# Gated recurrence, sample tokens: four heads stacked on the partitions, states as moving operand, updates in four row tiles

## The edit

The sample tokens of four heads (4 x 32) are stacked on the 128 partitions: ks, vs and KDs are side tiles of k, v and KD with the sample tokens of the heads beside each other, so that level products, transposes and the term of att come as two matmuls of 128x128 in place of eight small ones. For the term of the old states QD (128x32) becomes the weights and the states (128x512) the moving operand; the four heads of a group write four 32-partition strips of one bank. Each token then holds products with all eight samples' states: VectorE multiplies by a 0/1 mask, reduces over the samples, and an identity matmul adds the result to the output. The outer products use contraction 32 at partitions 0, 32, 64 and 96, into four banks. Scaling the states moves to GpSimd (even heads) and ScalarE (odd heads). All eight heads' states have a place of their own (heads 4 to 7 over the dead k and b), loaded in earlier phases, and the wait for the stores moves to the norm phase.

```diff
-    for n in range(2 * NS):
+    for n in range(P):
...
-        atts = sb("atts", [NS, HG * NS])
-
-        with Phase(nc, "dve pool cleared logged scanned later earlier exped q_factors k_factors products picked") as s:
+        att4 = sb("att4", [P, 2, P])
+        S0 = sb("S0", [P, 4, DB * P])
+        flat = lambda x: x[:, :, :].rearrange("p h t -> p (h t)")
+        state = lambda h: S0[:, h, :] if h < 4 else flat((k, b)[h // 2 - 2])[:, (h % 2) * DB * P:(h % 2 + 1) * DB * P]
+        four = lambda x, g: x[:, 4 * g:4 * g + 4, SEQ:N]
+        ks, vs, KDs = (sb(x, [P, HG, NS]) for x in ("ks", "vs", "KDs"))
+        side = lambda x, g: x[:, 4 * g:4 * g + 4, :].rearrange("p h t -> p (h t)")
+
+        with Phase(nc, "dve pool cleared beside logged scanned later earlier exped q_factors k_factors products picked") as s:
+            @s["block"].sync
+            def _(sp):
+                for h in range(4):
+                    sp.dma_start(state(h), dram["hgrn_s0"][0, :, h, :]).then_inc(ch.states_loaded[0], 16)
+
...
-                        out = atts[:, :].rearrange("p (h t) -> p h t", h=HG)
-                        m = ch.c(mask, NS)[:, 0:NS].bitcast(I32).unsqueeze(1).broadcast_to((NS, HG, NS))
-                        step(dve.copy_predicated(out, m, ch.bank[4][0:NS, 0:HG * NS].rearrange("p (h t) -> p h t", h=HG)))
+                        m = ch.c(mask).bitcast(I32).unsqueeze(1).broadcast_to((P, 2, P))
+                        step(dve.copy_predicated(att4[:, :, :], m, ch.bank[4][:, 0:2 * P].rearrange("p (g t) -> p g t", g=2)))
...
-                step(pool.memset(atts[:, :], 0.0))
+                step(pool.tensor_copy(ks[:, :, :], k[:, :, SEQ:N]))
+                step(pool.tensor_copy(vs[:, :, :], v[:, :, SEQ:N]))
+                pool.sem_inc(s["beside"], 1)
+                step(pool.memset(KDs[:, :, :], 0.0))
+                step(pool.memset(att4[:, :, :], 0.0))
                 pool.sem_inc(s["cleared"], 1)
...
-                        for h in range(HG):
-                            mm = pe.matmul(ch.bank[4][0:NS, h * NS:(h + 1) * NS], kk[:, h, SEQ:N], qq[:, h, SEQ:N],
-                                           start=True, stop=True)
+                        for g4 in range(2):
+                            mm = pe.matmul(ch.bank[4][:, g4 * P:(g4 + 1) * P], side(KDs if r else ks, g4), four(qq, g4), start=True, stop=True)
...
-                step(dve.tensor_tensor(KD[:, :, :], k[:, :, :], w[:, :, :], ALU.mult))
-
-        ktok, vtok = sb("ktok", [P, 3, D]), sb("vtok", [P, 3, D])
+                step(dve.tensor_tensor(KD[:, :, 0:SEQ], k[:, :, 0:SEQ], w[:, :, 0:SEQ], ALU.mult))
+                step(dve.tensor_tensor(KDs[:, :, :], k[:, :, SEQ:N], w[:, :, SEQ:N], ALU.mult))
+
+        ktok, vtok = sb("ktok", [P, NCH, D]), sb("vtok", [P, NCH, D])
+        tok4 = sb("tok4", [P, 4, P])
         with Phase(nc, "turned emptied") as s:
-            jobs = [(src, dst, c, half) for src, dst in ((KD, ktok), (v, vtok)) for c in range(3) for half in range(2)]
+            jobs = [(src, dst, c, half) for src, dst in ((KD, ktok), (v, vtok)) for c in range(NCH) for half in range(2)]
+
+            @s["block"].sync
+            def _(sp):
+                for h in range(4, HG):
+                    sp.dma_start(state(h), dram["hgrn_s0"][1, :, h - 4, :]).then_inc(ch.states_loaded[1], 16)
...
+                pe.wait_ge(s["emptied"], 1)
+                for j, src in enumerate((KDs, vs)):
+                    for g4 in range(2):
+                        mm = pe.transpose(ch.bank[0][:, (2 * j + g4) * P:(2 * j + g4 + 1) * P], side(src, g4), ch.c("ident"))
+                mm.then_inc(s["turned"], 1)
...
+                act.wait_ge(s["turned"], len(jobs) + 1)
+                act.activation(tok4[:, :, :].rearrange("p a d -> p (a d)"), ch.bank[0][:, :], ACT.Copy).then_inc(s["emptied"], 1)
+                act.wait_ge(s["emptied"], len(jobs) + 1)
...
+                for g4 in range(2):
+                    step(dve.tensor_tensor(vm[g4].rearrange("p (b v) -> p b v", b=DB), tok4[:, 2 + g4, :].unsqueeze(1).broadcast_to((P, DB, P)),
+                                           ch.c("batch").unsqueeze(2).broadcast_to((P, DB, P)), ALU.mult))
...
-        S0 = sb("S0", [P, 4, DB * P])
-        vm = [t[0:NS, :, :].rearrange("p h t -> p (h t)")[:, 0:DB * P] for t in (t1, t2)]
-        with Phase(nc, "loaded0 loaded1 loaded2 loaded3 prompt_stored stored masked o_done o_copied u_done added dve") as s:
-            loaded = (s["loaded0"], s["loaded1"], s["loaded2"], s["loaded3"])
-
+        spread = [flat(KD)[:, g4 * DB * P:(g4 + 1) * DB * P] for g4 in range(2)]
+        gathered = flat(KD)[:, 2 * DB * P:].rearrange("p (g d) -> p g d", g=2)
+        own = [slice(NS * j, NS * j + NS) for j in range(4)]
+        sets = [(g4, f) for g4 in range(2) for f in range(2)]
+        with Phase(nc, "wide_done gathered o_done o_copied u_done scaled_even scaled_odd added dve") as s:
             @s["block"].sync
             def _(sp):
-                for j in range(4):
-                    sp.dma_start(S0[:, j, :], dram["hgrn_s0"][0, :, j, :]).then_inc(loaded[j], 16)
-                sp.dma_start(dram["hgrn_p"], S1[:, :]).then_inc(s["prompt_stored"], 16)
+                sp.dma_start(dram["hgrn_p"], S1[:, :]).then_inc(ch.states_stored, 16)
                 for h in range(HG):
-                    sp.wait_ge(s["added"], 2 * (h + 1))
-                    sp.dma_start(dram["hgrn_s"][h // 4, :, h % 4, :], S0[:, h % 4, :]).then_inc(s["stored"], 16)
-                    if h < 4:
-                        sp.wait_ge(s["stored"], 16 * (h + 1))
-                        sp.dma_start(S0[:, h, :], dram["hgrn_s0"][1, :, h, :]).then_inc(loaded[h], 16)
-                sp.wait_ge(s["prompt_stored"], 16)
-                sp.wait_ge(s["stored"], 16 * HG)
+                    sp.wait_ge(s["added"], 8 * (h // 4) + 4 + h % 4 + 1)
+                    sp.dma_start(dram["hgrn_s"][h // 4, :, h % 4, :], state(h)).then_inc(ch.states_stored, 16)
+
+            @s["block"].tensor
+            def _(pe):
+                def update(n):
+                    g4, f = sets[n]
+                    for j in range(4):
+                        if n >= 2:
+                            pe.wait_ge(s["added"], 4 * (n - 2) + j + 1)
+                        pe.matmul(ch.bank[4 * ((n + 1) % 2) + j][:, :], tok4[own[j], g4, :], vm[g4][own[j], f * 512:(f + 1) * 512],
+                                  start=True, stop=True).then_inc(s["u_done"], 1)
+
+                for g4 in range(2):
+                    pe.wait_ge(ch.states_loaded[g4], 16 * 4)
+                    for f in range(2):
+                        for j in range(4):
+                            mm = pe.matmul(ch.bank[2 * g4 + f][own[j], :], QD[:, 4 * g4 + j, SEQ:N], state(4 * g4 + j)[:, f * 512:(f + 1) * 512],
+                                           start=True, stop=True)
+                    mm.then_inc(s["wide_done"], 1)
+                update(0)
+                pe.wait_ge(s["gathered"], 2)
+                for g4 in range(2):
+                    out = ch.bank[0][:, g4 * P:(g4 + 1) * P]
+                    pe.matmul(out, tok4[:, 2 + g4, :], att4[:, g4, :], start=True, stop=False)
+                    mm = pe.matmul(out, gathered[:, g4, :], ch.c("ident"), start=False, stop=True)
+                mm.then_inc(s["o_done"], 1)
+                pe.wait_ge(s["o_copied"], 1)
+                for n in range(1, len(sets)):
+                    update(n)
+
+            @s["block"].scalar
+            def _(act):
+                def scale(h):
+                    act.wait_ge(s["wide_done"], h // 4 + 1)
+                    for b_ in range(DB):
+                        part = state(h)[:, b_ * P:(b_ + 1) * P]
+                        ins = act.activation(part, part, ACT.Copy, scale=ebl[:, h, 2 + b_:3 + b_])
+                    ins.then_inc(s["scaled_odd"], 1)
+
+                scale(1)
+                act.wait_ge(s["o_done"], 1)
+                act.activation(o[:, :, SEQ:N], ch.bank[0][:, 0:HG * NS].rearrange("p (h t) -> p h t", h=HG), ACT.Copy).then_inc(s["o_copied"], 1)
+                for h in range(3, HG, 2):
+                    scale(h)
+                act.wait_ge(s["o_copied"], 1)
+
+            @s["block"].gpsimd
+            def _(pool):
+                for h in range(0, HG, 2):
+                    pool.wait_ge(s["wide_done"], h // 4 + 1)
+                    st = state(h).rearrange("p (b v) -> p b v", b=DB)
+                    pool.tensor_tensor(st, st, ebl[:, h, 2:].unsqueeze(2).broadcast_to((P, DB, P)), ALU.mult).then_inc(s["scaled_even"], 1)
 
             @s["block"].vector
             def _(dve):
                 step = Steps(dve, s["dve"])
-
...
-                    dve.wait_ge(s["u_done"], h + 1)
+                for g4 in range(2):
+                    dve.wait_ge(s["wide_done"], g4 + 1)
                     for f in range(2):
-                        part = S0[:, h % 4, f * 512:(f + 1) * 512]
...
```

(45 more changed lines are left out.)

## What the kernel has to compute

```python
def hgrn2_scan(S0, q, k, v, log_f):
    ...
    def step(S, inp):
        qc, kc, vc, gc = inp
        b = jnp.cumsum(gc, axis=2)
        o = jnp.einsum('bhtd,bhdv->bhtv', qc * jnp.exp(b), S)
        rel = b[:, :, :, None, :] - b[:, :, None, :, :]
        dec = jnp.where(tri, jnp.exp(jnp.where(tri, rel, 0.0)), 0.0)
        att = jnp.einsum('bhtd,bhtsd,bhsd->bhts', qc, dec, kc)
        o = o + jnp.einsum('bhts,bhsv->bhtv', att, vc)
        bl = b[:, :, -1:]
        S = jnp.exp(bl[:, :, 0])[..., None] * S + jnp.einsum('bhsd,bhsv->bhdv', kc * jnp.exp(bl - b), vc)
        return S, o
```

## The kernel as it stood

| | us |
|---|---|
| median of three runs | 2973.45 (2972.93 to 2973.86) |
| span of the profiled execution | 2970.3 |
| TensorE busy / VectorE busy / ScalarE busy / GpSimd busy | 2485.7 / 1526.9 / 1063.7 / 37.1 |

### Profiler output for the unedited kernel

How to read it: one execution, slowest core, us unless ns; L and a number is a source line. 1 busy time by engine, 2 the same in 40 slices (tenths; PEclk the granted TensorE clock), 3 DMA queues, 4 the chain that set the end, 5 groups by cost and what they waited for, 6 DMA issues and landing times. The chain is left out here.

```text
span 2970.3 us, 45276 instructions
## 1 busy us (share of the span) xinstructions
PE 2485.7 (84%) x17958; PEld 2220.2 (75%) x17958; DVE 1526.9 (51%) x2501; ACT 1063.7 (36%) x1922; POOL 37.1 (1%) x24
## 2 busy tenths in 40 slices
PE   6998677999694677869998944899989996678998
PEld 6886545999692676349997944599979885548998
DVE  3352644654564632776545463476453425635655
ACT  3221433543343222035434422165343213415543
POOL 0000000000000000000000040000000000000000
PEclk9798888999897877569999977599999897788999
DMA  6531553455241000024553401255535335263552
GB/s 229 189 89 49 199 176 130 161 164 165 83 131 50 5 2 33 15 75 157 165 168 115 149 0 34 87 167 164 165 119 194 125 108 173 78 204 126 164 167 90
DMA packets 108978, 361.07 MB, mean 122 GB/s; under 512 B 12773, under 2 KB 13669, under 8 KB 105189
## 3 DMA queue, kind: packets, MB, share of 16 engines
q1 hardware_dynamic: 106468, 354.02, 36.3%
q10 hardware_dynamic: 2304, 4.20, 0.4%
HBM read 346.20 MB, written 28.61 MB: 126 GB/s over the span
## 5 line engine op out<-in xcount | busy, mean ns | idle before, releaser
L301 PE MATMUL bank<-uh,parts 128*128 128x288 f32 x1856 | 554.4, 299 | 30.2 <-DVE ul L355 30.2
L593 DVE TENSOR_TENSOR parts<-ring,parts 128x1024 fp32r<-128x1024 f32 x328 | 401.0, 1225 | 338.9 <-ACT parts L523 338.9
L302 PE MATMUL bank<-ul,parts 128*128 128x288 f32 x1856 | 550.5, 297 | 0.0
L303 PE MATMUL bank<-uh,parts 128*128 128x288 f32 x1856 | 548.5, 296 | 0.0
L523 ACT ACTIVATE parts<-ring 128x1024 fp32r<-128x1024 f32 x328 | 345.8, 1058 | 496.9 <-issue 241.8
L301 PE MATMUL bank<-hidden_high,parts 128*128 128x288 f32 x1280 | 383.7, 300 | 34.2 <-DVE hidden_low L647 34.2
L302 PE MATMUL bank<-hidden_low,parts 128*128 128x288 f32 x1280 | 381.7, 298 | 0.0
L303 PE MATMUL bank<-hidden_high,parts 128*128 128x288 f32 x1280 | 380.2, 297 | 0.0
L301 PEld LDWEIGHTS bank<-uh,parts 128*128 128x128 f32 x1856 | 350.8, 189 | 31.9 <-DVE ul L355 31.5
L303 PEld LDWEIGHTS bank<-uh,parts 128*128 128x128 f32 x1856 | 352.4, 190 | 0.0
L302 PEld LDWEIGHTS bank<-ul,parts 128*128 128x128 f32 x1856 | 351.3, 189 | 0.4
(11 more groups left out here) (490 smaller groups left out, 3825.7 us busy)
## 6 DMA issues: line engine op xcount, KB each, us to landing
ring<-in_wts SPq DMA_DIRECT2D x428, 512.0 KB, 3.5
xp<-in_cmp SPq DMA_DIRECT2D x112, 256.0 KB, 3.0
raw<-in_slc SPq DMA_DIRECT2D x64, 256.0 KB, 3.6
shared<-in_slc SPq DMA_DIRECT2D x64, 256.0 KB, 3.4
out_win_out<-in_win SPq DMA_DIRECT2D x16, 1016.0 KB
raw<-in_winT SPq DMA_DIRECT2D x8, 1024.0 KB, 6.5
shared<-in_winT SPq DMA_DIRECT2D x8, 1024.0 KB, 6.6
w<-in_w SPq DMA_DIRECT2D x2, 2048.0 KB, 8.1
```

The source lines that it names most:

```text
L301: pe.matmul(out, wh, src_h(k), start=(start and k == 0), stop=False)
L302: pe.matmul(out, wh, src_l(k), start=False, stop=False)
L303: mm = pe.matmul(out, wl, src_h(k), start=False, stop=(stop and k == 7))
L593: dve.tensor_tensor(parts[:, n % NHIGH, 1, :], ring(ch, first + n), parts[:, n % NHIGH, 0, :].bitcast(F32), ALU.subtract).then_inc(s["spli ...
```

## Timing with the edit

The kernel now needs 1.5% less time.

The changed kernel takes 2929.05 us (2925.47 to 2930.05) against 2973.65 us (medians of four runs each), a ratio of 0.9845 (95% interval 0.9831 to 0.9859). The profiled execution spans 2923.6 us. From the first issue of the state phase to the first activation of the norm phase it was 69.05 us; now it is 25.21 us, 43.84 us less, and that is nearly all of the 44.60 us of the medians.

The account below looks back on a forecast made before the run. TensorE at half clock was taken to bound the 69 us sample phase; cut to about 24 us, it saves about 45, transposes give 2 more, masks cost 0.5, a split product 0.2: 2973.45 - 47, about 2926 us, range 2916 to 2942.

Parts of the forecast that it names:

- TensorE at half clock bounds the old phase: Sample phase, 69 us: TensorE sets the end, with outer products 26.4 us and state products 26.0 us, one after the other.
- Four strips overlap, 7 us for the state products at half clock: State products: 32 records in four overlapping strips, as in the attention layers, 0.21 us a record, 7 us in all.
- Row tiles mostly hidden behind VectorE: Outer products: 32 records, 7 us if four row tiles overlap, mostly hidden behind VectorE.
- The sum of the path, 24 us: State phase: products 7, mask and reduction 2.6, att and copy 1.5, head 3's scaling 2.2, additions 9; about 24 with barriers.
- head 3's scaling: On the state phase's path: scaling on ScalarE that waits for the copy of att's term, 2.2 us.
- the transposes: Outside the state phase: transposes and copies were to give back about 2 us more.
- the masks: Masks in the prompt's phase were to cost 0.5 us.
- the split product: A split product was to cost 0.2 us.
- The two other outcomes: Row tiles not overlapping: about 2939 us; neither strips nor row tiles overlapping: about 2978 us; chance of slower 0.02.
- the price of 0.94 us a record: TensorE's cost per outer-product record at half clock in the old kernel, used to price records without overlap.
- the 75 forecast: State phase without any overlap: 64 records, 60 us, plus exposed mask, reduction and scaling, 15 us: 75 us against 69.
- The sum to 2939: Without row-tile overlap, 28 records at 0.94 us stand on the path in place of the additions: about 2939 us.

## Afterwards

### Why the prediction was right, and where its reasons were not

**The main cause.** The state phase fell from 69.05 to 25.21 us because TensorE's matmuls no longer set its end: TensorE was busy 60.20 us in it and is busy 14.86 us now. With only the transfers moved out, the old matmuls kept the phase at 62.98 us, TensorE busy 60.17 us at a granted clock of 0.50. With the new matmuls, nothing overlapping and only 32 rows in use, the clock was 0.50 too and the phase 60.01 us. The same records over all 128 rows had a clock of 0.95 and a phase of 33.19 us. With the strips and row tiles it is 25.21 us. Taken in this order the 43.84 us are 6.1 from the transfers, 3.0 from the new order of work and the scaling on other engines, 26.8 from the clock that rose with full rows, and 8.0 from overlap.

The last two can stand in for each other, and the order decides their shares. The clock gives 26.8 us where nothing overlaps. Overlap at half clock throughout was not run; an estimate from the traces says that it would give nearly all of the 34.8 us alone. The changed kernel's first group of state products took 3.25 us at a clock of 0.52; at that rate the second is done at about 1853.4, before VectorE begins the mask of the second group at 1853.69. And with all state products put into one strip of 32 partitions, the last 24 row-tiled records ran at 0.50 throughout, while VectorE's last 13 additions took 7.87 us, as against 7.86. So the phase would be about 25 us at half clock too. What the runs show is that without both the phase is back at 60.01 us, that full rows without overlap bring it to 33.19, and both to 25.21.

That the clock depends on the rows was also seen from the other side: with 96 zero rows added to the old kernel's outer products, the transfers moved, it was at 0.98 to 1.00 for part of the phase, and 12.2 us were gone.

**TensorE at half clock bounds the old phase: right.** But the half clock was taken as a fixed condition. It came with the old matmuls: weights of 128x128 for only 4 moving columns, and outer products on 32 of 128 rows. Their records filled 60 of 63 us, and still the clock was 0.50. The zero rows show that the outer products had a part in it; no run changed the 4 columns alone. The Trainium skill, "TensorE: Matmul & The Clock Gate", section "What's actually happening", gives the same two levels, 1.2 and 2.4 GHz; the trace agrees, with records of 512 columns 0.85 us apart at a clock of 0.50 and 0.43 us apart at 1.00.

**Four strips overlap, 7 us for the state products at half clock: right in kind.** They took 5.2 us, the first group at a clock of 0.52 and the second at 1.00. Putting all in one strip made the phase 7.7 us longer.

**Row tiles mostly hidden behind VectorE: right.** With full 128-row products in their place the time was 2928.89 us against 2929.05, and the state phase 24.48 us against 25.21. The eight first records took 1.14 us in row tiles and 3.70 us without, both at full clock, 3.2 times. But the other 24 took 6.56 against 10.57 us, only 1.6 times: the row-tiled ones began at a clock of 0.50, and some waited for additions to free their banks. The Trainium skill, "TensorE: Matmul & The Clock Gate", section "Part 3: Packing small matmuls — row/col tiling", gives 3.07 times for four row tiles of 512 columns; the trace comes near it while the clock is full, with its 3.2.

**The sum of the path, 24 us: right by terms that offset each other.** That the total met the measured one so closely is in part luck. Measured against forecast: products ahead of VectorE's start 3.6 us against 7 (only the first group's stand there); mask and reduction 6.5 against 2.6, since both groups stand on the path and one reduction took 1.92 us; att and copy 2.5 against 1.5; head 3's scaling 2.4 against 2.2; additions 7.9 against 9; end of phase 2.4 against about 1.7 for barriers. Outside the phase, the transposes gave 1.6 us of the 2 forecast, the masks cost 0.8 against 0.5, and the split product 0.2 as forecast. Not counted were 0.6 us in the levels and 0.2 us in the norm phase. The stores of the states did end under the norm phase.

**The two other outcomes: wrong.** Without overlap of the row tiles 2939 us was forecast, with no overlap at all 2978 us, slower than before. The runs gave 2928.89 and 2934.94 us. The step that failed is the price of 0.94 us a record. It was read from records on 32 rows at half clock and carried over to records on 128 rows, which cost 0.43 us once the clock had risen. Even with 32 rows alone, nothing overlapping and the clock at 0.50 throughout, the phase was 60.01 us and not the 75 forecast, and the time 2964.34 us: a record cost 0.85 us, and mask, reduction and scaling, forecast as 15 us behind the records, ran beside them for the most part, since TensorE was busy for 57.45 of the 60.01 us. The sum to 2939 does not hold as written either: 28 records at 0.94 in place of additions of 9 us give about 2943; 2939 fits the 24 records that stand behind the copy.

**Open.** Overlap at half clock was not run, nor the 4 moving columns by themselves. Why the clock of the kernel with zero rows fell back between its faster rounds was not tried; nor was the share of the scaling on GpSimd and ScalarE measured by itself. The profiled spans differ by 46.7 us, about 2 us more than the medians, partly ahead of the mixer and behind it, where nothing was changed.

### What to carry to other kernels

When a TensorE stretch is full of records but its granted clock is 0.50, don't price new matmuls by the old records' durations: look first at how many rows the records use. In this kernel, filling all 128 rows in place of 32 took the clock from 0.50 to 0.95, and zero rows raised it for part of the time. Overlap by strips or row tiles pays only while TensorE still sets the end, so full clock and overlap can each leave little for the other. Measure an overlap by taking it away alone, look at the clock as you do, and take both away together before giving either one a share.

### What the runs showed of the hardware that was not expected

- A stream of records that fills TensorE can stay at half clock: 57.45 us busy of 60.00 us at 0.50 on 32 rows, against 0.95 for the same 72 records on 128 rows.
- Overlap can go with a lower clock: 24 row-tiled records began at 0.50 where the same number on 128 rows, one after the other, had 1.00 throughout. The fall came before these records, after TensorE had been idle for 3.85 us in place of 1.31 us, since the eight row-tiled records ahead took 1.14 us in place of 3.70. With all state products in one strip TensorE was idle for 2.32 us, the matmuls of att ran at full clock, and the 24 records at 0.50. Whether the idle time or the row tiles did it was not tried.
- Rows of zeros count: with 96 zero rows added, some of the old rounds ran at 0.98 to 1.00, and one of those took 4.10 us in place of 7.68.
